# A PEER block on one core: where the row operations of the gathered tokens stand in VectorE's order

## The chip, the cores and the metric

One Trainium2 chip, one of its cores. The metric is the device time of one launch in microseconds (us), the median of the runs. The matrix engine is called TensorE (PE in the profile; PEld is its loading of weights), the others VectorE (DVE), ScalarE (ACT), GpSimd (POOL) and SyncE (SP, which only issues the transfers of the weights).

## The reference, cut to what matters

Two transformer blocks run one after the other on 256 tokens of width 2048. The change touches only the last part, a PEER feed-forward: each token has 128 chosen experts (8 heads, 16 each) out of 16384.

```python
def chunk(args):
    hc, ec, gc = args
    u = jnp.take(u_tab, ec, axis=0)
    act = jax.nn.gelu(jnp.einsum('cd,ckd->ck', hc, u), approximate=False) * gc
    vv = jnp.take(v_tab, ec, axis=0)
    return jnp.einsum('ck,ckd->cd', act, vv)
```

## The kernel before, in words

The 256 tokens of the PEER part are dealt with in two ways.

**224 tokens densely.** All 16384 experts are computed: 128 panels of 128 experts for `u_tab`, then 128 for `v_tab`, in 8 groups of 16. A weight panel (1 MB, fp32) lands in `raw` in two halves, ScalarE rounds each half to its upper part (`split`, `w_hi`, L1325), VectorE subtracts to get the lower part (`lower`, `w_lo`, L1970), and TensorE does 16 pairs of matmuls with them (`chunk`, L608 and L610). This is one chunk. All of `raw`, `w_hi`, `w_lo` and the PSUM bank have two buffers, so chunk c + 2 takes the buffers of chunk c.

After the first 16 panels of `u_tab`, a loop runs over stages g = 0 to 6. Each has a **first layer** (16 chunks on panels of `u_tab`, for group g + 1) and a **second layer** (16 chunks on panels of `v_tab`, for group g, summed in `acc`). Stage 7 has only a second layer. In a first layer VectorE does for each chunk, in this order: `add_lower` (adds the chunk's lower half, L1980), `gated` (L2899: the gelu of the previous group times the gates `g_now`, into `p_raw`), `lower` for the chunk two ahead (two halves, L1970), and `gated_lower` (L2905: the lower part of `p_two`, what the second layer multiplies). ScalarE does: the copy out of PSUM (L1330), the gelu (L1854, which waits for `gated` since it overwrites what that reads), the two halves of `split` two chunks ahead (L1325), and `p_upper` (L1841). In a second layer VectorE does `add_upper` (L1991), half of `lower`, `add_rest` (L1995) and the other half; no gelu lies between.

**32 tokens by gathering.** The rows of their experts are fetched by an indirect transfer that GpSimd issues (`gather`, L1943), 128 rows of 8 KB at a time, 64 gathers in all: 32 from `u_rows`, then 32 from `v_rows`, into the two buffers `rows`. VectorE spends one **row operation** on each (`gathered_rows`): a product with a running sum over 2048 columns (L2878) for the first 32, a multiply and add into `y_tok` (L2884, L2886) for the others. Gather n waits until row operation n - 2 is done. Between the two kinds ScalarE applies one gelu to the 32 sums and VectorE multiplies it with the gates.

`OPS_IN` says how many row operations stand in the first and second layer of each stage, and `ROWS_USED` sums it up. Before the change each count of a first layer is 0 and all 64 stand in second layers, 10, 11, 11, 10, 10, 8 and 4 of them, spread over its 16 chunks by `rows_behind`, behind a chunk's other operations. GpSimd issues the gathers up to `ROWS_USED[2g - 1] + 2` before it waits for the end of first layer g - 1 and loads the gates of stage g (`g_now`, L1959).

`expert_values` is the second layer on TensorE. Its chunks multiply with the 16 tiles of `p_two`, so they need `gated_lower` of the first layer (`p_lo_done`). `p_ready` waits ahead of the first matmul until 14 of the 16 tiles are there, and for the 15th and the 16th ahead of their own matmuls.

Of the kernel before, what the change touches and what calls it, by code (L numbers as in the profile page):

```python
# [18 lines left out]
DT = D // P  # L19
# [42 lines left out]
PEER_G = 8  # L62
# [60 lines left out]
GATHERS = SLOTS // KQ  # L123


OPS_IN = (0, 10, 0, 11, 0, 11, 0, 10, 0, 10, 0, 8, 0, 4)
ROWS_USED = [sum(OPS_IN[:i]) for i in range(len(OPS_IN) + 1)]


# [108 lines left out]
def build(nc, a, out):  # L238
    with ExitStack() as ctx:
# [3 lines left out]
        def sem(name):  # L243
            return ctx.enter_context(nc.semaphore(name))
# [191 lines left out]
        p_hi_done, p_lo_done = sem("p_hi_done"), sem("p_lo_done")  # L436
# [31 lines left out]
        def pc(name, i=0, n=1):  # L468
            return par[:, PCOL[name] + i:PCOL[name] + i + n]
# [124 lines left out]
        def _(pe):  # L594
# [556 lines left out]
            for t in range(10):  # L1151
# [6 lines left out]
                for k in range(1, 6):  # L1158
                    i = k - 1
# [128 lines left out]
            def expert_values(c, g, p):  # L1288
                def p_ready(k):
                    if k == 0:  # L1290
                        pe.wait_ge(p_lo_done, g * DT + (DT - 2))
                    if k >= DT - 2:
                        pe.wait_ge(p_lo_done, g * DT + (k + 1))
                chunk(c, g * DT, p, DT, p_ready, whole=WHOLE, width=TD)
                chunk(c + 1, g * DT, p, whole=WHOLE, width=TD)
                with pe.Fori(1, DT // 2) as i:
                    for j in range(2):
                        chunk(c + j, g * DT + i, p, whole=WHOLE, width=TD)
# [20 lines left out]
        def _(act):  # L1319
# [424 lines left out]
            for t in range(10):  # L1744
# [5 lines left out]
                for k in range(1, 6):  # L1750
                    i = k - 1
# [73 lines left out]
            for n in range(TD // 4):  # L1825
                b, at = n // 4, 4 * (n % 4)
# [32 lines left out]
            def second_splits(g):  # L1859
                with act.Fori(0, DT // 2) as i:  # L1860
                    for j in range(2):
                        split(N_PEER + 2 * DT + j + 2, g * DT + i)

            first_layer(0)
            second_splits(0)
            with act.Fori(1, 3) as g:
                first_layer(g)
                second_splits(g)
            act.wait_ge(rows_used, GATHERS)
            nc.scalar.activation(act_of[:], dots[:], ACT.Gelu).then_inc(gate_exp, 1)  # L1870
            with act.Fori(3, PEER_G - 2) as g:
                first_layer(g)
                second_splits(g)
            g = PEER_G - 2
# [90 lines left out]
        def _(dve):  # L1965
# [389 lines left out]
            n = prep.step(nc.vector.tensor_tensor(shift_c, pc("mu_prev", 0, 30), pc("mu_next", 0, 30), ALU.add))  # L2355
# [6 lines left out]
            n = prep.step(nc.vector.tensor_scalar(half_rk, pc("r_k", 0, 8), 0.5, None, ALU.mult))  # L2362
# [104 lines left out]
            def kd_rows(m):  # L2467
                kd = bk[m % 3][:, 1, :, :]
                return rw.step(nc.vector.tensor_tensor(kd, kd, twice_of(8 + m), ALU.mult))
# [169 lines left out]
            for t in range(10):  # L2639
# [3 lines left out]
                if t == 0:  # L2643
                    n = n0
                elif prepare:
                    running_sum(t, 0)
                for k in range(1, 6):
                    i = k - 1
                    if invert:
                        mask_t1(t - 1, k)  # L2650
                    if prepare and k == 1 and t:
                        n = running_sum(t, 1)
# [20 lines left out]
                    if prepare and k == 2 and t:  # L2673
                        n = kd_rows(t)
# [59 lines left out]
            for u in range(8):  # L2734
# [4 lines left out]
                for s, r, v, n in parts:  # L2739
                    k = top.step(nc.vector.max(v[:, 0:8], s))  # L2740
# [7 lines left out]
                for s, r, v, n in parts:  # L2748
                    k = top.step(nc.vector.max(v[:, 8:16], r))
                top.wait(k)  # L2750
                for s, r, v, n in parts:
                    k = top.step(nc.vector.max_index(n[:, 8:16], v[:, 8:16], r))
            top.wait(k)
            for tt in range(TT):
                for side in range(2):
                    k = top.step(nc.vector.tensor_copy(
                        top_f[:, tt, side], top_i[:, tt].rearrange("p (h s) k -> p s k h", s=2)[:, side]))
# [10 lines left out]
            for tt in range(TT):  # L2768
                v = top_v[:, tt].rearrange("p (h s) k -> p h s k", s=2)
                for i in range(K_TOP // 2):  # L2770
                    n = ROW_N[i]
# [3 lines left out]
                k = top.step(nc.vector.tensor_tensor(  # L2775
                    cand[:, :, ROW_AT[K_TOP // 2]:NCAND], v[:, :, 0, K_TOP // 2:K_TOP],
                    v[:, :, 1, 0:1].to_broadcast([P, PEER_H, K_TOP // 2]), ALU.add))
                top.wait(k)
                for h in range(PEER_H):
                    k = top.step(nc.vector.max(best_v[:, tt, h, 0:8], cand[:, h, :]))  # L2780
# [3 lines left out]
                for h in range(PEER_H):  # L2784
                    k = top.step(nc.vector.match_replace(rest[:, h, 0:NCAND], best_v[:, tt, h, 0:8], cand[:, h, :], LOWEST))
                top.wait(k)
                for h in range(PEER_H):
                    k = top.step(nc.vector.max(best_v[:, tt, h, 8:16], rest[:, h, 0:NCAND]))
                top.wait(k)
                for h in range(PEER_H):  # L2790
                    k = top.step(nc.vector.max_index(best_i[:, tt, h, 8:16], best_v[:, tt, h, 8:16], rest[:, h, 0:NCAND]))
# [4 lines left out]
            k = top.step(nc.vector.tensor_copy(lead, bests[:, :, 0:1]))  # L2796
# [4 lines left out]
            for tt in range(TT):  # L2801
                k = top.step(nc.vector.tensor_copy(place[:, tt], best_i[:, tt].rearrange("p h k -> p k h")))
# [19 lines left out]
            for tt in range(TT):  # L2822


                k = top.step(nc.vector.tensor_tensor(hot[:], by_slot(place[:, tt]), by_place(count_h[:, 1]), ALU.is_ge))
                top.wait(k)
                k = top.step(nc.vector.tensor_tensor(picked[:], hot[:], by_place(top_d[:, tt]), ALU.mult))
                top.wait(k)
                picked_sum(slot[:, 0, tt].rearrange("p (h k) -> p k h", h=PEER_H))
                k = top.step(nc.vector.tensor_tensor(picked[:], hot[:], by_place(count_h[:, 2]), ALU.mult))  # L2830
                top.wait(k)
                picked_sum(row_at[:])
                k = top.step(nc.vector.tensor_tensor(place_j[:], place[:, tt], row_at[:], ALU.subtract))
                top.wait(k)
                k = top.step(nc.vector.tensor_tensor(hot[:], by_slot(place_j[:]), by_place(count_h[:, 0]), ALU.is_equal))
                top.wait(k)
                k = top.step(nc.vector.tensor_tensor(picked[:], hot[:], by_place(top_f[:, tt, 1]), ALU.mult))
# [3 lines left out]
            k = top.step(nc.vector.tensor_reduce(gate_s[:, 0, :], bests, AX, ALU.add))  # L2841
            top.wait(k)
            k = top.step(nc.vector.reciprocal(gate_s[:, 1, :], gate_s[:, 0, :]))
# [13 lines left out]
            for n in range(TD // 4):  # L2857
# [5 lines left out]
                for x in range(4):  # L2863
                    t = 4 * n + x
# [6 lines left out]
            def gathered_rows(n):  # L2871

                dve.wait_ge(rows_loaded[n % 2], 16 * (n // 2 + 1))
                got, of = rows[n % 2][:], n % GATHERS
                if n == 0:
                    dve.wait_ge(k_swapped, 32 + (3 * KQ - 1) * 16)
                if n < GATHERS:
                    last = nc.vector.tensor_tensor_reduce(got, got, h_tok[:], 1.0, 0.0, ALU.mult, ALU.add,  # L2878
                                                          dots[:, of:of + 1])
                else:  # L2880
                    dve.wait_ge(rows_used, n)
                    if of == 0:
                        dve.wait_ge(best_ready, 2)
                        last = nc.vector.tensor_scalar(y_tok[:], got, act_of[:, 0:1], None, ALU.mult)  # L2884
                    else:
                        last = nc.vector.scalar_tensor_tensor(y_tok[:], got, act_of[:, of:of + 1], y_tok[:],  # L2886
                                                              ALU.mult, ALU.add)
                last.then_inc(rows_used, 1)

            def rows_behind(g, t):  # L2890

                at = ROWS_USED[2 * g + 1]
                for n in range(OPS_IN[2 * g + 1]):
                    if n * DT // OPS_IN[2 * g + 1] == t:
                        gathered_rows(at + n)

            def gated(i, j, g):
                dve.wait_ge(gelu_done, g * DT + i * 2 + (FFN_Q * FQT + j + 1))
# [8 lines left out]
            def first_layer(g):  # L2907
                if g == 0:
                    dve.wait_ge(gates_copied, 2 * (TD // 4))
                else:  # L2910
                    dve.wait_ge(g_loaded, g * 16)
                for i in range(DT // 2):
                    for j in range(2):
                        add_lower(N_PEER + DT + j, g * DT + i * 2 + (C_PEER + j + 1), stage[j][:, 0:TD], TD)
                        gated(i, j, g)
                        lower(N_PEER + DT + j + 2, g * DT + i, whole=WHOLE)
                        gated_lower(i, j, g, p_hi[:, i * 2 + j, :], p_lo[:, i * 2 + j, :])
                    if g == 3 and i == 0:
                        dve.wait_ge(gate_exp, 2)
                        nc.vector.tensor_tensor(act_of[:], act_of[:], gate_of[:], ALU.mult).then_inc(best_ready, 1)  # L2920

            def second_layer(c, g, i, j, next_part=True):
                it = g * DT + i
# [9 lines left out]
            for g in range(PEER_G - 2):  # L2933
                first_layer(g)
                for i in range(DT // 2):
                    for j in range(2):
                        second_layer(N_PEER + 2 * DT, g, i, j)
                        rows_behind(g, i * 2 + j)
            g = PEER_G - 2
            first_layer(g)  # L2940
            dve.wait_ge(g_loaded, (g + 1) * 16)
            for i in range(DT // 2):
                for j in range(2):
                    gated(i, j, g + 1)
                    second_layer(N_PEER + 2 * DT, g, i, j)
                    gated_lower(i, j, g + 1, h_hi[:, i * 2 + j, 0:TD], h_lo[:, i * 2 + j, 0:TD])
                    rows_behind(g, i * 2 + j)
            g = PEER_G - 1

            dve.wait_ge(peer_turned, 7)  # L2950
# [8 lines left out]
            for j in range(2):  # L2959
                t = DT - 2 + j  # L2960
# [100 lines left out]
```

## Time and profile before

| | |
|---|---|
| median of 3 runs | 3505.45 us (3504.35 to 3505.92) |
| profiled execution, its own time | 3504.35 us |
| its span in the trace | 3502.6 us |
| TensorE busy | 3336.8 us (95%) |
| VectorE busy | 2565.5 us (73%) |
| ScalarE busy | 1585.9 us (45%) |
| GpSimd busy | 138.0 us (4%) |
| HBM, mean over the span | 187 GB/s |

Spans and positions are in us from the start of the span. A busy TensorE is one that has a matmul in flight. The stages of the dense part run from 2264.75 us to the end. "Idle before" is the time in which an engine did nothing ahead of an instruction, and the arrow names what ended it.

### The profile page before, as it was taken

The page shows a single profiled execution, that of the slowest core. Times are in us where ns is not written, and L with a number is a line of the kernel's source. Part 1 is how long each engine was busy: PE and PEld are TensorE (multiplying, and loading weights), DVE is VectorE, ACT ScalarE, POOL GpSimd, SP SyncE. Part 2 cuts the span into 40 slices and gives each one's busy share as a digit, 9 for nine tenths or more (in the row PEclk, how much of TensorE's full clock was granted, in tenths as well). Part 3 has the DMA queues.
Part 4 walks back from the last instruction along what each step waited for, and adds up shares of the span by engine and source line. Part 5 has one row for each costly group of instructions (what it writes and reads, how often), then busy time and mean ns, then how long its engine had stood idle before and what let it go on. Part 6 is the DMA issues. An engine that isn't in the chain of part 4 may idle for free.

```text
span 3502.6 us, 68565 instructions
## 1 busy us (share of the span) xinstructions
PE 3336.8 (95%) x24838; PEld 2970.9 (85%) x24838; DVE 2565.5 (73%) x4414; ACT 1585.9 (45%) x2501; POOL 138.0 (4%) x122
## 2 busy tenths in 40 slices
PE   8999899999999899988888899899999999999998
PEld 6888788888888787767777789799999999999998
DVE  6766587776868778776765669878777777877686
ACT  5445444444444455533333422454545545454543
POOL 0000000000000000000000001101010110101000
PEclk9999999999999999999999999999999999999999
DMA  5545545555555544420003445578787787878664
GB/s 196 175 133 167 168 156 171 189 174 193 173 190 178 173 144 142 139 97 12 6 27 99 166 144 167 204 240 315 263 303 277 284 298 259 312 241 315 226 230 168
DMA packets 174996, 658.20 MB, mean 188 GB/s; under 512 B 19744, under 2 KB 28064, under 8 KB 165280
## 3 DMA queue, kind: packets, MB, share of 16 engines
q1 hardware_dynamic: 159744, 559.15, 47.8%
q0 software_dynamic: 15104, 97.03, 7.4%
q8 instruction: 98, 1.61, 0.2%
q14 instruction: 50, 0.41, 0.0%
HBM read 637.99 MB, written 17.04 MB: 187 GB/s over the span
## 4 chain that ended last, share of the span: by engine, by line
PE 68%; DVE 21%; ACT 5%; DMA 3%; issue 2%; ACTq 0%; DVEq 0%; SPq 0%
PE bank L608 37%; PE bank L610 19%; DVE w_lo L1970 9%; PE bank L946 5%; ACT w_hi L1325 4%; DMA raw<-in_v_tab 2%; PE bank L1230 2%; DVE p_raw L2899 1%; DVE hot_row L2865 1%; DVE stage L1980 1%; DVE p_two L2905 1%; DVE hot_col L2860 1%; DVE rows L2878 1%; PE bank L631 1%; DVE proj L2528 1%
## 5 line engine op out<-in xcount | busy, mean ns | idle before, releaser
L608 PE MATMUL bank<-h_two,w_hi 128*128 128x512 f32 (+1 forms) x5360 | 1826.2, 391 | 50.4 <-DVE h_two L2028 20.5
L610 PE MATMUL bank<-h_two,w_lo 128*128 128x256 f32 (+1 forms) x5360 | 1468.8, 274 | 0.0
L1970 DVE TENSOR_TENSOR w_lo<-raw,w_hi 128x1024 fp32r<-128x1024 f32 (+1 forms) x1054 | 1229.3, 1185 | 271.3 <-ACT w_hi L1325 266.4
L1325 ACT ACTIVATE w_hi<-raw 128x1024 fp32r<-128x1024 f32 (+1 forms) x1054 | 1046.1, 1024 | 487.0 <-PE bank L610 230.2
L608 PEld LDWEIGHTS bank<-h_two,w_hi 128*128 128x128 f32 x5360 | 1009.7, 188 | 240.0 <-issue 39.2
L610 PEld LDWEIGHTS bank<-h_two,w_lo 128*128 128x128 f32 x5360 | 1019.6, 190 | 1.1 <-issue 0.7
L608 PE MATMUL bank<-p_two,w_hi 128*128 128x448 f32 x1792 | 571.2, 377 | 8.0 <-DVE p_two L2905 5.3
L610 PE MATMUL bank<-p_two,w_lo 128*128 128x224 f32 x1792 | 476.5, 266 | 0.0
L608 PEld LDWEIGHTS bank<-p_two,w_hi 128*128 128x128 f32 x1792 | 337.0, 188 | 42.1 <-DVE p_two L2905 7.3
L610 PEld LDWEIGHTS bank<-p_two,w_lo 128*128 128x128 f32 x1792 | 343.1, 191 | 0.0
L608 PE MATMUL bank<-f_two,w_hi 128*128 128x512 f32 x704 | 254.3, 402 | 13.4 <-DVE f_two L2299 13.4
L1330 ACT ACTIVATE stage<-bank 128x256 f32<-128x256 f32 (+1 forms) x242 | 89.3, 369 | 385.5 <-PE bank L610 385.3
L610 PE MATMUL bank<-f_two,w_lo 128*128 128x256 f32 x704 | 200.9, 285 | 0.0
L1991 DVE TENSOR_TENSOR acc<-acc,bank 128x224 f32<-128x224 f32 (+1 forms) x192 | 76.3, 397 | 149.1 <-PE bank L610 148.9
L608 PEld LDWEIGHTS bank<-f_two,w_hi 128*128 128x128 f32 x704 | 135.4, 192 | 47.3 <-DVE f_two L2299 14.7
L1985 DVE TENSOR_TENSOR stage<-stage,bank 128x256 f32<-128x256 f32 x130 | 54.4, 419 | 121.3 <-ACT stage L1330 121.1
L610 PEld LDWEIGHTS bank<-f_two,w_lo 128*128 128x128 f32 x704 | 135.0, 192 | 0.0
L1230 PE MATMUL bank<-h_f,raw 128*128 128x224 f32 x512 | 108.0, 357 | 0.0
L1854 ACT ACTIVATE u_act<-stage 128x224 f32 x112 | 43.8, 391 | 122.2 <-DVE p_raw L2899 122.2
L1230 PEld LDWEIGHTS bank<-h_f,raw 128*128 128x128 f32 x512 | 93.6, 193 | 0.5 <-issue 0.4
L1980 DVE TENSOR_TENSOR acc<-acc,bank 128x256 f32 (+1 forms) x48 | 20.2, 422 | 90.3 <-ACT acc L1330 90.3
L1279 PEld LDWEIGHTS bank<-hot_row,hot_col 128*128 128x128 f32 x448 | 59.3, 202 | 27.0 <-DVE hot_row L2865 19.8
(401 smaller groups left out, 3303.1 us busy)
## 6 DMA issues: line engine op xcount, KB each, us to landing
raw<-in_u_tab SPq DMA_DIRECT2D x256, 512.0 KB
raw<-in_v_tab SPq DMA_DIRECT2D x256, 512.0 KB
raw<-in_w_up SPq DMA_DIRECT2D x176, 512.0 KB
raw<-in_w_in SPq DMA_DIRECT2D x174, 512.0 KB
raw<-in_w_out SPq DMA_DIRECT2D x64, 512.0 KB
raw<-in_w_down SPq DMA_DIRECT2D x64, 512.0 KB
raw<-in_w_pq SPq DMA_DIRECT2D x32, 512.0 KB
gates<-g_stage POOLq DMA_DIRECT2D x14, 896.0 KB, 6.0
```

Source lines behind the costliest of these rows:

```text
L608: nc.tensor.matmul(o[:, 0:2 * width].rearrange("p (a t) -> p a t", a=2), wh, pair[:, :, 0:width], start=(k == 0), stop=False)
L610: last = nc.tensor.matmul(o[:, width:2 * width], wl, pair[:, 0, 0:width], start=False, stop=(k == nk - 1))
L946: return nc.tensor.matmul(o, lhs, rhs, start=start, stop=stop)
L1230: last = nc.tensor.matmul(bank[c % 2][:, 0:TD], raw[c % 2][:, k * P:(k + 1) * P], h_f32[:, k, 0:TD], start=(k == 0), stop=(k == DT - 1))
L1279: last = nc.tensor.matmul(bank[3 + n % 2][:, x * P:(x + 1) * P], hot_col[n % 2][:, x, :], hot_row[n % 2][:, x, :], start=True, stop=True)
L1325: nc.scalar.activation(w_hi[c % 2][:, at:end], raw[c % 2][:, at:end], ACT.Copy).then_inc(hi_done, 1)
L1330: nc.scalar.activation(dst, bank[c % 2][:, 0:width], ACT.Copy).then_inc(copied, 1)
L1854: nc.scalar.activation(tile_of(u_act, i * 2 + j), stage[j][:, 0:TD], ACT.Gelu).then_inc(gelu_done, 1)
L1970: nc.vector.tensor_tensor(w_lo[c % 2][:, at:end], raw[c % 2][:, at:end], w_hi[c % 2][:, at:end].bitcast(F32), ALU.subtract).then_inc(lo_do ...
L1980: nc.vector.tensor_tensor(dst, dst, bank[c % 2][:, width:2 * width], ALU.add).then_inc(drained, 1)
L1985: nc.vector.tensor_tensor(dst, dst, bank[c % 2][:, T:2 * T], ALU.add).then_inc(added, 1)
L1991: nc.vector.tensor_tensor(dst, dst, bank[c % 2][:, 0:width], ALU.add).then_inc(acc_upper, 1)
```

## The change

Three things are edited.

1. `OPS_IN` gives each first layer 4 row operations and the second layers 4, 4, 4, 4, 7, 7 and 6: 28 and 36, still 64. `rows_behind` puts them at the end of a step of two chunks (`i`, 0 to 7) in both layers: 4 of them stand behind steps 0, 2, 4 and 6.
2. The gelu of the 32 sums on ScalarE, and VectorE's multiplication behind it, move from stage 3 to stage 4, since the 32nd sum is now ready one stage later.
3. `p_ready` waits for 15 tiles instead of 14 ahead of the first matmul, and for the 16th ahead of its own.

```diff
-OPS_IN = (0, 10, 0, 11, 0, 11, 0, 10, 0, 10, 0, 8, 0, 4)
+OPS_IN = (4, 4, 4, 4, 4, 4, 4, 4, 4, 7, 4, 7, 4, 6)
...
                 def p_ready(k):
                     if k == 0:
-                        pe.wait_ge(p_lo_done, g * DT + (DT - 2))
-                    if k >= DT - 2:
-                        pe.wait_ge(p_lo_done, g * DT + (k + 1))
+                        pe.wait_ge(p_lo_done, g * DT + (DT - 1))
+                    if k == DT - 1:
+                        pe.wait_ge(p_lo_done, g * DT + DT)
...
-            with act.Fori(1, 3) as g:
+            with act.Fori(1, 4) as g:
                 first_layer(g)
                 second_splits(g)
             act.wait_ge(rows_used, GATHERS)
             nc.scalar.activation(act_of[:], dots[:], ACT.Gelu).then_inc(gate_exp, 1)
-            with act.Fori(3, PEER_G - 2) as g:
+            with act.Fori(4, PEER_G - 2) as g:
...
-            def rows_behind(g, t):
-
-                at = ROWS_USED[2 * g + 1]
-                for n in range(OPS_IN[2 * g + 1]):
-                    if n * DT // OPS_IN[2 * g + 1] == t:
-                        gathered_rows(at + n)
+            def rows_behind(x, i):
+
+                at = ROWS_USED[x]
+                for n in range(at, ROWS_USED[x + 1]):
+                    if (n - at) * 8 // OPS_IN[x] == i:
+                        gathered_rows(n)
...
-                    if g == 3 and i == 0:
+                    if g == 4 and i == 0:
                         dve.wait_ge(gate_exp, 2)
                         nc.vector.tensor_tensor(act_of[:], act_of[:], gate_of[:], ALU.mult).then_inc(best_ready, 1)
+                    rows_behind(2 * g, i)
...
                 for i in range(DT // 2):
                     for j in range(2):
                         second_layer(N_PEER + 2 * DT, g, i, j)
-                        rows_behind(g, i * 2 + j)
+                    rows_behind(2 * g + 1, i)
...
                     gated_lower(i, j, g + 1, h_hi[:, i * 2 + j, 0:TD], h_lo[:, i * 2 + j, 0:TD])
-                    rows_behind(g, i * 2 + j)
+                rows_behind(2 * g + 1, i)
```

## Rows read from the trace of the kernel before

**Rows 1.** The page: busy time, and the chain by engine.

```profile
PE 3336.8 (95%) x24838; PEld 2970.9 (85%) x24838; DVE 2565.5 (73%) x4414; ACT 1585.9 (45%) x2501; POOL 138.0 (4%) x122
PE 68%; DVE 21%; ACT 5%; DMA 3%; issue 2%; ACTq 0%; DVEq 0%; SPq 0%
```

**Rows 2.** Windows in first and second layer 0: length; PE, PEld, DVE, ACT, POOL busy; clock; DMA.

```profile
2300.00:2320.00 20.00, 20.00 (x130) 19.07 (x129) 14.02 (x20) 11.65 (x21) 0.00 (x0) 1.00 0.64 208
2360.00:2380.00 20.00, 20.00 (x128) 18.90 (x128) 17.19 (x23) 7.57 (x8) 5.94 (x3) 1.00 0.93 333
```

**Rows 3.** What TensorE waited for, 2264 to 3490 (us in total, times, longest).

```profile
PE bank L608 <- DVE p_two L2905: 5.3, 7, 0.8
PE bank L608 <- DVE acc L1995: 2.6, 3, 2.0
```

**Rows 4.** Timeline of the last chunk of first layer 0 (start, us, engine).

```profile
2337.76 0.38 PE L608 MATMUL bank<-h_two,w_hi 128*128 128x448 f32 x1
...
2338.35 0.39 DVE L1980 TENSOR_TENSOR stage<-stage,bank 128x224 f32<-128x224 f32 x1
...
2339.32 0.39 ACT L1854 ACTIVATE u_act<-stage 128x224 f32 x1 [1.01 <-DVE p_raw L2899]
2339.62 2.00 ACT L1325 ACTIVATE w_hi<-raw 128x1024 fp32r<-128x1024 f32 x2
...
2340.70 2.36 DVE L1970 TENSOR_TENSOR w_lo<-raw,w_hi 128x1024 fp32r<-128x1024 f32 x2 [1.50 <-ACT w_hi L1325]
...
2342.77 0.37 PE L608 MATMUL bank<-p_two,w_hi 128*128 128x448 f32 x1
...
2343.36 0.39 DVE L1980 TENSOR_TENSOR stage<-stage,bank 128x224 f32<-128x224 f32 x1
```

**Rows 5.** The chain in first layer 2 (start, us, what): one turn, and the ninth.

```profile
2606.73 2.36 DVE w_lo L1970 x2
2609.09 0.30 DVE p_two L2905
...
2609.69 0.47 DVE p_raw L2899
...
2610.59 1.05 ACT w_hi L1325
...
2646.19 2.36 DVE w_lo L1970 x2
```

**Rows 6.** The row operations: all of each kind, then one in the chain.

```profile
L2878 DVE CUSTOM_DVE_ANT_0 rows<-rows,h_tok x32: 2283/2285/2290, 2351.9 to 2751.5; 128x2048 f32<-128x2048 f32 x32
L2886 DVE SCALAR_TENSOR_TENSOR h_tok<-rows,act_of,h_tok x31: 2341/2345/2350, 2847.4 to 3392.7; 128x2048 f32<-128x2048 f32 x31
```

```profile
2683.94 2.20 DVE rows L2878
...
2686.15 0.30 DVE acc L1991
```

**Rows 7.** End of stage 6's first layer: PE's wait and recovery, then DVE's wait.

```profile
3331.98 0.74 PE L608 MATMUL bank<-p_two,w_hi 128*128 128x448 f32 x1 [2.04 <-DVE acc L1995]
...
3335.51 0.37 PE L608 MATMUL bank<-p_two,w_hi 128*128 128x448 f32 x1
```

```profile
3329.58 0.54 DVE L2899 TENSOR_TENSOR p_raw<-u_act,g_now 128x224 f32<-128x224 f32 x1 [5.34 <-DMA g_now<-gates]
```

**Rows 8.** The window behind the wait of 2.04 us (columns of rows 2).

```profile
3332.00:3333.00 1.00, 1.00 (x3) 0.96 (x4) 1.00 (x2) 0.74 (x1) 0.00 (x0) 0.50 0.28 53
```

**Rows 9.** A wait of 1.66 us earlier, and the clock behind it.

```profile
1352.80 0.66 PE L904 MATMUL bank<-cst,prob 128*128 128x128 f32 x4 [1.66 <-DVE prob L2427]
```

```profile
1352.80:1358.00 5.20, 5.20 (x31) 4.66 (x32) 3.56 (x7) 2.49 (x3) 0.00 (x0) 1.00 0.45 126
```

**Rows 10.** ACT's waits for weights in second layer 0, and one load in the chain.

```profile
ACT w_hi L1325 <- DMA raw<-in_v_tab: 33.8, 21, 4.6
```

```profile
2694.26 8.22 DMA raw<-in_v_tab
```

## The prediction on record

> **What bounds the kernel now.** I read the page first: TensorE is busy for 95% of the span, and the chain is TensorE for 68% and VectorE for 21% [rows 1]. That VectorE's share is so large asks for a closer look. The windows of one first and one second layer show TensorE busy all the time in both, while VectorE is busy 14.02 of 20 us in the first and 17.19 in the second, where the row operations stand and the transfers take 0.93 of the DMA engines against 0.64 [rows 2]. So by busy time a first layer looks like the place with room. The list of TensorE's waits says what there is to win in all the stages: 5.3 and 2.6 us, 7.9 together [rows 3]. The clock fell once behind one of them.
>
> The timeline of one chunk of a first layer shows how near VectorE is to the edge though it idles [rows 4]. TensorE's chunks start at 2337.76 and 2342.77: 5.01 us each. VectorE adds the finished chunk at 2338.35 and again at 2343.36, also 5.01 us apart. Between them it idles 1.50 us, but that idle time waits for ScalarE, and ScalarE had waited 1.01 us for VectorE's `gated` before it could do the gelu and `w_hi`. It is one ring through both engines: add, gated, gelu, half a split, lower, gated_lower, add. The chain of first layer 2 shows what the ring takes when nothing else holds it: 2.36 (both halves of `w_lo`), twice 0.30 (`gated_lower` and the add), 0.47 (`gated`), then 0.43 on ScalarE's side and 1.05 for half of `w_hi`; eight turns from 2606.73 to 2646.19 are 39.46 us, 4.93 each [rows 5]. TensorE needs 5.01. The ring has 0.08 us to spare in each chunk, not 1.50.
>
> **The change part by part.**
>
> *28 row operations come into first layers.* Each lies in VectorE's order between `gated_lower` and the next `add_lower`, so in series with the ring: ScalarE's next gelu waits for the `gated` behind it. One lasts 2285 ns alone and takes 2.21 us of the order in the chain (2683.94 to 2686.15); the second kind lasts 2345 ns, so I take 2.27 [rows 6].
>
> First, how far ahead VectorE is: the first half of `w_lo` is done half of 2.36 us after 2340.70, at 2341.88, and TensorE starts on it at 2342.77, 0.89 later [rows 4]. The first row operation of a layer thus delays by 2.21 - 0.08 = 2.13 us, of which 0.89 are covered: TensorE waits 1.24. Three chunks give 0.24 back; the next one costs 2.13 - 0.24 = 1.89, and so do the third and fourth. By the end of the layer VectorE is late by four operations less what 14 further turns give back: 4 x 2.21 - 14 x 0.08 = 7.72 us. The last tile of `p_two` is what TensorE waited for already (up to 0.8 us, [rows 3]), so this lateness shows there in full. Row operations are products in stages 0 to 3 and additions in 4 to 6 (4 x 0.06 = 0.24 more): 4 x 7.72 + 3 x 7.96 = 54.8 us. Bounds: nothing, if the idle 1.50 us took them in; 28 x 2.27 = 63.6, if no turn gave anything back.
>
> *28 fewer in second layers.* There VectorE's work is hidden already: TensorE waited for nothing in them but the end of stage 6. Worth nothing; at most the 7.9 us of [rows 3] and the clock's fall. What lateness a layer leaves is TensorE's own by then, and nothing catches it up. In stages 4 to 6 the second layers get 7, 7 and 6 instead of 10, 8 and 4. Only stage 6 has more, 2 x 2.34 = 4.7 us in 80, where VectorE's chunk is 0.47 + 0.30 + 2.36 + 0.30 + 0.30 = 3.7 of 5.01 and six operations add 0.9 each on the mean: hidden.
>
> *`p_ready`.* With tile 16 late anyhow, waiting for tile 15 at the start moves a wait and adds none by itself. But it makes one long wait: 1.89 for `w_lo` and then 1.18 + 0.30 for the second half and `gated_lower`, 3.4 us. The only longer wait in these stages is 2.04 us, and behind it the granted clock was 0.50, which is 1.2 GHz [rows 7, 8]; at 3335.51 a matmul took 0.37 us again, as before the wait: six pairs took 3.53 us from 3331.98 to 3335.51 instead of 6 x 0.313 = 1.88 (5.01 over 16 pairs), a loss of 1.65. Tile 16 comes 4.93 us behind tile 15 and 15 pairs take 4.70, which hides 0.23, so 1.42 in each of stages 0 to 5: 8.5 us. In stage 6 the late TensorE meets the existing wait for the gates (VectorE stood still 5.34 us, TensorE 2.04): that wait shrinks to 0.6 and its own fall of the clock goes: -1.65.
>
> *The waits of 1.89 us.* After a wait of 1.66 us the clock stayed at 1.00 [rows 9], after 2.04 it fell; 1.89 lies between, nearer to 2.04. Where the second wait of a layer is followed by slow matmuls, VectorE regains its lead of 0.89 meanwhile, the third wait is 1.24 and does no harm: net 1.65 + 0.24 - 0.89 = 1.00 a stage, 7.0 in seven. I take half, 3.5. Bounds: 0, and three falls a stage: 3 x (1.24 + 1.65) + 1.24 = 9.9 us in place of 1.24 + 3 x 1.89 = 6.9, so 3.0, or 21 in seven.
>
> *The gathers in first layers.* One per 20 us beside the loads of weights. ScalarE waited for weights 21 times in second layer 0, and a load there took 8.22 us [rows 10]. In a first layer a load has from 2341.88 to two turns behind 2339.62, 2349.64: 7.76 us. With one gather per 20 us in place of one per 8 I take loads to be shorter than that: nothing. Bound: 8.22 + 0.2 to issue less 7.76, 0.6 at each of 28, 17 us. The Trainium skill ("DMA: Bandwidth & Descriptors", "Issuing engines are not separate DMA queues") says that transfers interleave on the same 16 engines whoever issues them. By that rule moving the gathers moves their crowding with them, and the second bound is the nearer one; the DMA shares of [rows 2] fit it.
>
> *The moved gelu and multiplication* are one small operation each in either stage: nothing.
>
> Sum: 54.8 + 8.5 - 1.65 + 3.5 = 65.2 us. On the profiled execution's own time, 3504.35 (span 3502.6 and 1.75 around it), this is 3569.6; that execution lies 1.1 under the median of 3505.45. I say 3570.
>
> **The rivals.**
>
> *The idle time takes them in (no change, 3505).* VectorE idles 1.50 us a chunk, 6.0 in four, against one operation of 2.2. For it: the busy shares [rows 2]. Against it: the ring [rows 4, 5]. It decides if the lateness behind a row operation stays under 0.89, so if ScalarE's split can go on without the `gated` behind it; the order of its instructions says no. The Trainium skill ("Perfetto Trace Analysis", "Identifying the Most-Contended Engine" and "Optimization Strategy") calls occupancy a fair measure for VectorE and says that interleaving regimes with different bottlenecks may help; by it this is the case to expect. 7%.
>
> *The relief wins (faster).* The crowded second layers lose 28 operations and gathers; if the wait for the gates and the ends of the stages go, it is at most 7.9 + 1.65 = 9.6 us: 3496. It decides only if first layers cost under that, a third of a microsecond for each operation moved. 3%.
>
> *Weights come late as well (slower still).* The mechanism of [rows 10] in first layers, 17 us more, or the clock falls behind every wait, 17 more than my 3.5: about 3587 for either. The transfers speak for it, the lower rate of gathers against it. 16%.
>
> *The forecast*, 74%, its own range 3555 to 3582: without any fall of the clock it is 3560.
>
> **How the numbers follow.** A difference under 0.2% (7 us) can't be told from none. Slower 74 + 16 = 90%, of which I give one to the relief of some wait I did not see: faster 4%, same 7%, slower 89%. The range leaves out the two small cases and reaches into the slower one: 3550 to 3590.
>
> **What the profile after would show.** TensorE waits for `w_lo` (L1970) or `p_two` (L2905) in first layers, some four per stage, 1.2 to 1.9 us, and about 3.4 at the start of second layers, with a clock of 0.50 behind the latter; in all some 50 to 60 us of waits. VectorE's chain in first layers holds the row operations L2878 and L2886. A first layer takes 80.2 us now and about 88 to 89 up to the last tile of `p_two`. Second layers keep 5.0 us a chunk, with fewer waits for `raw`. Wrong would be: TensorE's waits unchanged (the idle time took them), waits of ScalarE for `in_u_tab` in first layers (the rival with late weights), or waits for `rows` on VectorE.

## The result, and the profile after

The changed kernel takes 3560.93 us (median of 4 runs, 3556.6 to 3565.51) against 3505.68 us before (4 runs, 3504.35 to 3508.52): a ratio of 1.0156, 95% interval 1.0139 to 1.0174, 55 us slower. Run again in another session it took 3563.31 against 3504.66 (1.0166, 1.0144 to 1.0188). The forecast was 3570, its range 3550 to 3590.

The page of the changed kernel (busy time, then the chain by engine), against [rows 1]:

```profile
PE 3345.1 (94%) x24838; PEld 2975.9 (84%) x24838; DVE 2556.5 (72%) x4414; ACT 1582.7 (45%) x2501; POOL 140.7 (4%) x122
PE 72%; DVE 19%; ACT 5%; issue 2%; DMA 1%; ACTq 0%; DVEq 0%; SPq 0%
```

The totals tell nearly nothing: TensorE is busy 8.3 us longer with the same 24838 matmuls, and no other engine gains more than 3 us. The waits of TensorE in the dense part (us in total, times, longest), against [rows 3], do:

```profile
PE bank L608 <- DVE w_lo L1970: 30.6, 21, 1.7
PE bank L608 <- DVE p_two L2905: 21.4, 7, 3.1
PE bank L608 <- DVE acc L1995: 1.6, 1, 1.6
```

They are 53.6 us in place of 7.9. Three in each of seven first layers are for `w_lo`, and one at the start of each second layer is for `p_two`. VectorE and ScalarE, in a window of first layer 0 (columns of [rows 2]), are as idle as before, and now TensorE idles too:

```profile
2300.00:2320.00 20.00, 18.40 (x118) 17.30 (x117) 13.98 (x20) 11.17 (x19) 1.32 (x1) 1.00 0.73 249
```

The chain through first layer 0 (start, us, what) shows the ring of [rows 5] with a row operation in it:

```profile
2279.94 2.36 DVE w_lo L1970 x2
...
2284.88 2.36 DVE w_lo L1970 x2
2287.24 0.30 DVE p_two L2905
2287.54 2.20 DVE rows L2878
...
2292.02 2.36 DVE w_lo L1970 x2
...
2296.95 2.36 DVE w_lo L1970 x2
```

Turns take 4.94, then 7.14 with the row operation, then 4.93. The timeline at the end of that layer, behind its fourth row operation, answers to [rows 4]:

```profile
2331.29 2.29 DVE L2878 CUSTOM_DVE_ANT_0 rows<-rows,h_tok 128x2048 f32<-128x2048 f32 x1
...
2333.50 0.38 DVE L1980 TENSOR_TENSOR stage<-stage,bank 128x224 f32<-128x224 f32 x1
...
2334.48 0.39 ACT L1854 ACTIVATE u_act<-stage 128x224 f32 x1 [3.57 <-DVE p_raw L2899]
...
2335.85 2.36 DVE L1970 TENSOR_TENSOR w_lo<-raw,w_hi 128x1024 fp32r<-128x1024 f32 x2 [1.50 <-ACT w_hi L1325]
...
2338.57 0.74 PE L608 MATMUL bank<-p_two,w_hi 128*128 128x448 f32 x1 [3.04 <-DVE p_two L2905]
```

ScalarE stands for 3.57 us because the `gated` it needs is behind the row operation, and VectorE then idles its 1.50 us for ScalarE all the same. TensorE waits 3.04 us, and the clock is at half speed behind it (window, columns of [rows 2]), as in [rows 8]:

```profile
2339.00:2341.00 2.00, 2.00 (x8) 1.82 (x8) 0.49 (x2) 1.59 (x3) 0.59 (x1) 0.50 0.85 324
```

The trace can be cut at the first matmul of the dense part (first layer 0) and its last one. This length is steadier than the time of a run: 1226.7 us before, 1287.2 and 1286.9 in two profiles of the changed kernel, 60.4 more on the mean. (The first matmul stands at 2261.55 us in the profile of before, not at 2264.75.) What lies ahead of it is the same code in all kernels here, yet in the twelve profiles of this study it ends between 2249.9 and 2265.2 us. The profiled execution of the changed kernel took 3553.24 us and not more because its dense part began 11.6 us earlier than that of before. In what follows "dense part" is this length.

### The profile page after: what moved, and what is told of

Read it like the earlier page. It is cut to its first block, busy times and chain, and to the rows that moved or that the text cites. A ratio compares the mean times of both kernels' runs of the same rounds, so it can differ in the third digit from the quotient of the medians.

```text
span 3551.5 us, 68558 instructions
## 1 busy us (share of the span) xinstructions
PE 3345.1 (94%) x24838; PEld 2975.9 (84%) x24838; DVE 2556.5 (72%) x4414; ACT 1582.7 (45%) x2501; POOL 140.7 (4%) x122
## 4 chain that ended last, share of the span: by engine, by line
PE 72%; DVE 19%; ACT 5%; issue 2%; DMA 1%; ACTq 0%; DVEq 0%; SPq 0%
PE bank L608 40%; PE bank L610 20%; DVE w_lo L1970 7%; PE bank L946 5%; ACT w_hi L1325 3%; PE bank L1230 2%; DVE p_raw L2899 1%; DVE hot_row L2865 1%; DVE rows L2878 1%; DVE p_two L2905 1%; DVE stage L1980 1%; DVE hot_col L2860 1%; DVE h_tok L2886 1%; PE bank L631 1%; DVE proj L2528 1%
## 5 line engine op out<-in xcount | busy, mean ns | idle before, releaser
L1325 ACT ACTIVATE w_hi<-raw 128x1024 fp32r<-128x1024 f32 (+1 forms) x1054 | 1045.8, 1024 | 481.4 <-PE bank L610 407.8
L608 PE MATMUL bank<-p_two,w_hi 128*128 128x448 f32 x1792 | 582.0, 382 | 23.0 <-DVE p_two L2905 21.4
```

The source lines that it names most:

```text
L608: nc.tensor.matmul(o[:, 0:2 * width].rearrange("p (a t) -> p a t", a=2), wh, pair[:, :, 0:width], start=(k == 0), stop=False)
L1325: nc.scalar.activation(w_hi[c % 2][:, at:end], raw[c % 2][:, at:end], ACT.Copy).then_inc(hi_done, 1)
```

## The experiments

Each time is a median with the ratio to the kernel before in the same session.

**The changed kernel again.**

> The changed kernel once more, as the measure for the three beside it. By the ring through VectorE and ScalarE (each row operation in a first layer adds 2.2 us in series) it is 50 to 60 us above the kernel before, with waits of TensorE of about 1.2, 1.6, 1.6 and 3.0 us in each first layer.

3563.31 us, 1.0166 (1.0144 to 1.0188); dense part 1286.9. TensorE's waits were 30.7, 21.5 and 1.3 us, the same to 0.3 us. First layers from stage 1 on took 88.1 to 88.9 us from their first matmul to that of the second layer, against 80.2 to 80.6 before. A stage is measured below from the first matmul of its first layer to that of the next stage.

**Row operations shorter.** The 28 operations in first layers work on 64 of 2048 columns, so the sums of the gathered tokens are incomplete; the gathers, steps and waits stay.

```diff
-                        gathered_rows(n)
+                        gathered_rows(n, 64 if x % 2 == 0 else D)
```

> The changed kernel with all its gathers, waits and steps, but the 28 row operations of first layers work on 64 of the 2048 columns (the sums of the gathered tokens are left incomplete). If VectorE's time in the ring is the cost: each is some 0.1 to 0.2 us instead of 2.2, which the 0.08 us a chunk nearly covers, TensorE's waits in first layers vanish, and the time is that of the kernel before within 5 us. If the gathers beside the loads of weights cost (the rival): a good part of the 55 us stays, with waits of ScalarE for weights in first layers.

3501.31 us, 1.0002 (0.9990 to 1.0013); dense part 1224.5. All of the loss is gone, with every gather in its new place. TensorE's waits in the dense part:

```profile
PE bank L608 <- DVE p_two L2905: 3.9, 7, 0.6
PE bank L608 <- DVE acc L1995: 2.6, 1, 2.6
```

So it is VectorE's time in its order that costs, not the transfers, and not the moved gelu.

**The same operations in the idle time.** Each of the 28 stands between `gated` and `lower` of its step's second chunk, at full length. The multiplication with the gates in stage 4 stays ahead of them.

```diff
                         gated(i, j, g)
+                        if j == 1:
+                            rows_behind(2 * g, i)
                         lower(N_PEER + DT + j + 2, g * DT + i, whole=WHOLE)
...
-                    rows_behind(2 * g, i)
```

> The changed kernel with the same 4 row operations per first layer, the same gathers and the same steps, but each put between the `gated` and the `lower` of the step's second chunk, where VectorE idles 1.50 us for ScalarE. By the ring only 2.21 - 1.50 = 0.71 us of each stays in series, 4 x 0.71 - 14 x 0.08 = 1.7 us per stage: 3505 + 12 = 3517, and TensorE's waits in first layers shrink to under 1 us. If it is VectorE's total work, or the gathers' transfers beside the loads, that costs (the rivals): as the changed kernel, 3555 to 3565.

3513.6 us, 1.0022 (1.0009 to 1.0034); dense part 1242.3, 15.6 more than before where I expected 12, and 44.7 less than the changed kernel. The timeline of VectorE in first layer 0 shows what is left in series: from the `w_lo` ahead of the row operation to the next one (2291.26 to 2296.82) a turn is 5.56 us instead of 4.94.

```profile
2291.26 2.36 DVE L1970 TENSOR_TENSOR w_lo<-raw,w_hi 128x1024 fp32r<-128x1024 f32 x2 [1.50 <-ACT w_hi L1325]
...
2294.61 2.27 DVE L2878 CUSTOM_DVE_ANT_0 rows<-rows,h_tok 128x2048 f32<-128x2048 f32 x1
...
2296.82 2.35 DVE L1970 TENSOR_TENSOR w_lo<-raw,w_hi 128x1024 fp32r<-128x1024 f32 x2
```

VectorE no longer idles ahead of that `w_lo`. Over the whole dense part the seven first layers are 16.7 us longer than before and the second ones 4.0 shorter; stage 7, which began at half speed in this profile, is 2.8 longer. Same engine, same operations, same gathers: the place in the order alone is worth about 45 us of 60.

**Half of them.** 2 operations in each first layer, the others in second layers.

```diff
-OPS_IN = (4, 4, 4, 4, 4, 4, 4, 4, 4, 7, 4, 7, 4, 6)
+OPS_IN = (2, 6, 2, 6, 2, 6, 2, 6, 2, 9, 2, 9, 2, 8)
```

> The changed kernel with 2 instead of 4 row operations in each first layer (behind steps 0 and 4), the others in second layers. By the ring a first layer's lateness is 2 x 2.21 - 14 x 0.08 = 3.3 us, 23 us in seven, and the start of second layers waits about 1.0 us with no fall of the clock: 3529. If the cost goes with the number of operations or gathers moved (the rival): half of 55, 3533. If it is a fixed cost of having the gathers or operations in first layers at all: 3550 or more.

3538.88 us, 1.0096 (1.0074 to 1.0117); dense part 1262.5. 34 us is more than my 24, and the stages say why. In stages 0 to 3 the two layers together take 165.6 us against 162.6 to 163.5 before: 2.5 us a stage on the mean, where 3.3 was expected. The waits there were 1.2, 1.3 and 0.8 us. The excess is in the second layers of the last stages, with 9, 9 and 8 operations in pairs of chunks, 84.7, 84.1 and 97.0 us. In the last of them two chunks with one operation take VectorE 10.14 us (from 3400.31 to 3410.45) where TensorE needs 10.02, the eighth operation stands behind the last chunk (3430.71), and TensorE waits for it:

```profile
3433.11 1.27 PE L1304 MATMUL bank<-count,h_tok 128*128 128x32 f32 x5 [5.61 <-DVE h_tok L2886]
```

My experiment thus moved a second thing, and only stages 0 to 3 test the ring. It also shows that the second layer of stage 6 has no room for 8 row operations placed in this way beside `gated` and `gated_lower`.

**The former waits for the tiles.** The changed kernel with `p_ready` as before.

```diff
-                        pe.wait_ge(p_lo_done, g * DT + (DT - 1))
-                    if k == DT - 1:
-                        pe.wait_ge(p_lo_done, g * DT + DT)
+                        pe.wait_ge(p_lo_done, g * DT + (DT - 2))
+                    if k >= DT - 2:
+                        pe.wait_ge(p_lo_done, g * DT + (k + 1))
```

> The changed kernel with the former waits on the tiles of p_two (14 tiles ahead of the first matmul, tiles 15 and 16 ahead of their own). If the long wait at the start of second layers costs only by the fall of the clock behind it: the wait of 3.0 us splits into 1.6 us at the start and about 1.4 us ahead of the 16th tile, the clock stays at full speed there, and the time is 1.4 us less in each of six or seven stages, 8 to 10 us under the changed kernel. If the place of the wait does not matter (the rival): no change, within 2 us.

3551.56 us, 1.0140 (1.0119 to 1.0160), beside 3563.31 for the changed kernel in the same session; dense part 1279.6, 7.3 less. The wait at the start of second layer 0 has split in two, and the clock stays up around both (timeline, then window). So it is at the start of six of the seven second layers; in stage 4 half speed followed a wait of 1.75 us. Stage by stage, against the changed kernel run beside it, stages 0, 2, 3 and 4 are 1.3 to 1.4 us shorter and stages 1 and 5 2.6 and 2.5. Stage 6 is 1.6 longer, since the wait behind the gates is 2.67 us here with half speed behind it, not 1.28 without, and stage 7, which began at half speed, is 1.6 longer as well.

```profile
2340.76 0.46 PE L608 MATMUL bank<-p_two,w_hi 128*128 128x448 f32 x1 [1.69 <-DVE w_lo L1970]
2347.05 0.47 PE L608 MATMUL bank<-p_two,w_hi 128*128 128x448 f32 x1 [1.29 <-DVE p_two L2905]
```

```profile
2340.00:2350.00 10.00, 7.95 (x49) 7.28 (x49) 7.82 (x12) 5.50 (x9) 0.59 (x1) 1.00 0.94 351
```

**That edit alone**, on the kernel before.

```diff
-                        pe.wait_ge(p_lo_done, g * DT + (DT - 2))
-                    if k >= DT - 2:
-                        pe.wait_ge(p_lo_done, g * DT + (k + 1))
+                        pe.wait_ge(p_lo_done, g * DT + (DT - 1))
+                    if k == DT - 1:
+                        pe.wait_ge(p_lo_done, g * DT + DT)
```

> The kernel before with only the edit of the waits on the tiles of p_two. By the trace of before the first 15 tiles are there 0.6 us behind the earliest start, and the wait of 0.77 us ahead of the 16th tile shrinks by as much: no change, within 2 us, and no fall of the clock. The rival, that the edit costs 1.4 us a stage by itself, gives 3515.

3502.5 us, 1.0003 (0.9989 to 1.0016); dense part 1227.7. By itself it costs nothing. It costs something only on top of late row operations, 1.3 to 2.6 us in each of stages 0 to 5, where it turns two short waits into a long one.

**No work in second layers.** The kernel before with all 64 row operations on 64 columns; here too the sums of the gathered tokens are incomplete.

```diff
-                        gathered_rows(at + n)
+                        gathered_rows(at + n, 64)
```

> The kernel before with all 64 row operations on 64 of the 2048 columns (the sums of the gathered tokens are left incomplete): the floor of what emptying second layers of VectorE's work can give. If second layers hide the row operations: 0 to 3 us less, from the stages 1 and 2 whose second layers take 0.5 and 0.8 us longer than the others. If the crowded second layers cost (the rival, that the relief is worth something): up to 9.6 us less.

3500.95 us, 1.0001 (0.9988 to 1.0014); dense part 1228.2, with waits of 5.4, 2.0 and 1.0 us. So VectorE's row operations in second layers cost nothing that can be told, and there was no relief to be had there.

**The gates later.** The kernel before; in stage 6 the first two `gated` stand behind the drains of the first two chunks. Their `gated_lower` and the layer's first row operation then stand behind the second chunk.

```diff
-            dve.wait_ge(g_loaded, (g + 1) * 16)
...
+                    if i:
+                        gated(i, j, g + 1)
                     second_layer(N_PEER + 2 * DT, g, i, j)
+                    if i == 0:
+                        if j == 0:
+                            dve.wait_ge(g_loaded, (g + 1) * 16)
+                        gated(i, j, g + 1)
...
```

> The kernel before; in the second layer of stage 6 the first two `gated` stand behind the first two chunks' drains instead of ahead of them, so that VectorE does not stand still for the gates with the drain of chunk 0 behind. If TensorE's wait of 2.04 us there and the slow matmuls behind it are only that: 3.7 us less, 3502. If the drain of chunk 1 is late in its place (the rival): no change or 1 to 2 us more.

3496.98 us, 0.9991 (0.9975 to 1.0007): no difference that can be told. In place of the wait of 2.04 us [rows 7] the longest of that layer is now

```profile
3338.41 0.46 PE L608 MATMUL bank<-p_two,w_hi 128*128 128x448 f32 x1 [0.56 <-DVE acc L1995]
```

with no half speed behind it, and the layer is 2.1 us shorter. But stage 7 began with slow matmuls in this profile and took 2.7 us more; the dense part is 1227.2.

**Halves in the idle time.** Each of the 28 operations is cut into two of 1024 columns, one in each chunk of its step, between `gated` and `lower`; two partial sums are added up for the first kind.

```diff
                         gated(i, j, g)
+                        if i % 2 == 0:
+                            half_rows(ROWS_USED[2 * g] + i // 2, j)
                         lower(N_PEER + DT + j + 2, g * DT + i, whole=WHOLE)
...
-                    rows_behind(2 * g, i)
```

> The changed kernel with the same 28 row operations of first layers, each cut into two halves of 1024 columns, one in the 1.50 us in which VectorE waits for ScalarE in each of the step's two chunks (the sums of the first kind are added up from two partial columns). A half is some 1.15 us. If only what is longer than that idle time is in series: no lateness, no waits in first layers, a dense part of 1224 to 1228 us against 1226.7 before and 1287 changed, in all 3500 to 3505. If any operation put there costs (the rival, since the one of 2.2 us cost 1 to 3 us a stage): 3510 or more.

3505.45 us, 1.0004 (0.9994 to 1.0014); dense part 1231.5. The halves fit (timeline of VectorE in first layer 0): 1.21 us, and still 0.37 us idle behind it, a turn of 5.03.

```profile
2290.62 2.36 DVE L1971 TENSOR_TENSOR w_lo<-raw,w_hi 128x1024 fp32r<-128x1024 f32 x2 [0.35 <-ACT w_hi L1326]
...
2294.07 1.21 DVE L2902 CUSTOM_DVE_ANT_0 rows<-rows,h_tok 128x1024 f32<-128x1024 f32 x1
...
2295.65 2.36 DVE L1971 TENSOR_TENSOR w_lo<-raw,w_hi 128x1024 fp32r<-128x1024 f32 x2 [0.37 <-ACT w_hi L1326]
```

My expectation for the dense part, 1224 to 1228, missed by 3.5 us, and that is in first layer 0 (86.35 us against 80.9 to 81.6 in the later ones): its first half stands ahead of the first chunk's `lower`, a whole chunk earlier than the operation did, and waits for gather 0. TensorE then waited 2.82 us, with half speed behind it. What VectorE waited for there:

```profile
DVE rows L2902 <- DMA rows<-in_u_rows,expert_of: 4.0, 1, 4.0
```

**Halves and later gates together.** Both edits above in one kernel.

> The kernel of the halves with the later `gated` at the start of the second layer of stage 6 as well. If the two are independent: the dense part is some 2 us shorter than with the halves alone (1222 to 1226), which over all the runs is 0.1% and hard to tell: 3498 to 3503. Against it: 6 instead of 4 row operations in that second layer, 4.7 us more of VectorE's work, which could bring TensorE's waits there back: 3505.

3502.07 us, 0.9998 (0.9988 to 1.0008); dense part 1231.0. No version beats the kernel before by more than can be told.

## Why the prediction was right

*The ring of 4.93 us beside TensorE's 5.01.* Right, and the whole case. Emptying the operations brings the loss to nothing, and moving them into the idle time takes 45 of 60 us away.

*The waits in each first layer.* Predicted 1.24, 1.89, 1.89 and 3.37 us, measured 1.19, 1.60, 1.60 and 3.04 in stage 0. The length of a first layer tells more than the idle times, which count only from the modelled end of the last matmul. From its first matmul to that of the second layer, 1.24 + 1.89 + 1.89 + 3.37 = 8.39 more was forecast (8.63 in the last three stages). Stage 1 went from 80.21 to 88.63, 8.4; the seven together gained 57.1 us against 4 x 8.39 + 3 x 8.63 = 59.5. The missing 2.4 are in stages 0, 2 and 3, whose first layers were a little longer before (81.2, 80.6 and 80.6), and in stage 4, which holds the one short operation (L2884, 1.29 us), priced like the others in the forecast. In stage 0 of before the first 1.85 us ran at half speed.

*The fall of the clock at the start of second layers.* Right in its cause, and too small by 2 us: half speed stood behind the wait in all seven stages. Forecast was 1.42 in six stages less 1.65 in the seventh, 6.9. Against the kernel with the old waits, stages 0 to 5 cost 10.5 and stage 6 gave back 1.6, which is 8.9. The dense parts differ by 7.3 because the other kernel lost 1.6 in stage 7. Two steps were wrong. A stage was priced at 1.42 everywhere, but it cost 1.3 to 1.4 in four stages and 2.6 and 2.5 in stages 1 and 5, where the slow matmuls lasted longer: in stage 1, where the wait ended at 2509.91 us, the clock was still at 0.50 from 2513 to 2516; in stage 0, where it ended at 2338.57, the clock was at 1.00 from 2342.1 to 2344. And in stage 6 the clock fell at the start too, and the wait for the gates did not shrink to 0.6: it was 1.55, with no fall behind it. The prediction held the arrival of the gates fixed. GpSimd issues their load behind the last `gated` of the first layer, so it came late with the rest, and VectorE stood still for 6.22 us, not less than the 5.34 of [rows 7] (timelines of before, then of the changed kernel):

```profile
3320.37 0.57 POOL L1959 DMA_DIRECT2D g_now<-gates  x1 [79.36 <-DVE p_raw L2899]
```

```profile
3369.89 0.57 POOL L1959 DMA_DIRECT2D g_now<-gates  x1 [4.39 <-DVE p_raw L2899]
...
3379.99 0.55 DVE L2899 TENSOR_TENSOR p_raw<-u_act,g_now 128x224 f32<-128x224 f32 x1 [6.22 <-DMA g_now<-gates]
```

*The waits of 1.89 us.* This term was mis-sized. I counted 3.5 us for falls behind half of them. None of the 21 waits for `w_lo`, up to 1.7 us, was followed by half speed in either profile of the changed kernel: 0.

*Second layers, the gathers, the moved gelu, `p_ready` by itself.* All taken at nothing. The runs bear it out within some 2 us (dense parts of 1228.2, 1224.5 and 1227.7 against 1226.7); the moved gelu was not tried by itself, it is in the 1224.5. In the changed kernel ScalarE's waits for weights fell from 206.2 and 38.6 us to 61.0 and 3.4 in the dense part, a real relief that reached nobody, since TensorE had not waited for it. By the rule of the Trainium skill that transfers interleave on the same engines ("DMA: Bandwidth & Descriptors", "Issuing engines are not separate DMA queues") I had called the bound of 17 us the nearer one. The crowding is seen (DMA share 0.73 in the window above, 0.64 in [rows 2]), but with one gather per 20 us ScalarE waited for weights of `u_tab` only twice, 3.4 us in all and both at the end of second layers: the bound of nothing was the right one.

*The sum.* Forecast were 54.8 for the ring, 6.9 for the long waits and 3.5 for falls behind the others, 65.2. The kernel with the old waits, which has the ring alone, is 53.0 above before (1.6 of it in stage 7, so 51.4 for the ring), the long waits add 7.3 (8.9 less that 1.6), and the last term is 0: 60.3. So the forecast had the ring some 3 us too high and the long waits 2 too low, and that these cancel in part is luck. The medians moved by 55 and 59. The dense part of their executions was not measured; what they lack to 60 lies well within the 15 us by which the part ahead of the dense one varies.

*The rivals.* The idle time that takes the operations in (the rule on occupancy of the Trainium skill, "Perfetto Trace Analysis", "Identifying the Most-Contended Engine", points to it) fell for the order that the change wrote, and stands for another: put between `gated` and `lower` in pieces of 1.21 us, shorter than the idle 1.50, they cost nothing but the first one's wait for its gather. VectorE's idle time was real, but it was behind the wrong instruction. The relief fell with the emptied second layers (1228.2, no gain), late weights with the shortened operations (1224.5, no loss, every gather in its new place).

## What to carry to other kernels

Idle time of an engine is room only at the point of its order where it idles. If it idles for a partner that in turn waits for it, add up the ring and compare it with the period of the engine that bounds the kernel: here 4.93 against 5.01, a margin of 0.08 us where the busy share said 1.50. Work put into such a ring has to be no longer than the wait that it stands in, or it belongs where no ring closes, as in the second layers.

## What the runs showed of the hardware

Waits of TensorE of up to 1.7 us between dense fp32r matmuls left the granted clock at 1.00 (all 21 for `w_lo` in the changed kernel); of seven between 1.69 and 1.75 us with the old waits for tiles one was followed by 0.50, and so was each of the seven of 3.04 to 3.10 us at the start of second layers. Between these the length of the wait does not settle it: behind 2.04 us (before), 2.21 us (the operations in the idle time) and 2.67 us (the former waits) the clock fell, behind 2.16 us (the halves) and 2.77 us (two per layer; timeline, then window) it did not. What decides there is open.

```profile
3356.31 0.46 PE L608 MATMUL bank<-p_two,w_hi 128*128 128x448 f32 x1 [2.77 <-DVE acc L1995]
```

```profile
3356.31:3360.00 3.69, 3.69 (x23) 3.50 (x24) 3.69 (x7) 1.28 (x2) 0.00 (x0) 1.00 0.68 222
```

The clock also fell with no wait at all. With the gates later, the 32 matmuls of 32 columns that turn the gathered sums (timeline), back to back, were followed by half speed (window):

```profile
3399.74 4.20 PE L1304 MATMUL bank<-count,h_tok 128*128 128x32 f32 x32
3403.75 0.72 PE L608 MATMUL bank<-h_two,w_hi 128*128 128x448 f32 x1
```

```profile
3402.50:3405.00 2.50, 2.50 (x13) 2.41 (x13) 1.67 (x4) 0.00 (x0) 0.00 (x0) 0.54 0.86 254
```

In the profiles of before and of the changed kernel the same matmuls had no such fall, and stage 7 took 80.19 us instead of 82.87. Half speed at the start of stage 7 stood in five of the twelve profiles with no wait ahead of it; what sets it off is not shown. A gain of 2 us elsewhere can be lost to it.
